# Five changed instruction orders on VectorE and ScalarE in a two-block float32 network

## What was changed

Five orders change; in four of them no instruction is added or taken away.

1. The first chunk's states are copied by ScalarE, one copy of 128 x 512 for two heads in place of two copies of 128 x 256 by VectorE. It stands in steps 39 and 41 behind `split_hi(m + 4)`. VectorE keeps the second chunk's addition and waits for the copy.
2. In the first two steps of `ups`, VectorE evacuates the unit and splits the weight before it applies the head norm of blocks 6 and 7.
3. In `wo`, ScalarE makes `memh` and the squares ahead of `split_hi`, and VectorE makes `meml` and the sum ahead of its wait for the unit.
4. In `xk`, VectorE makes the low operand and the sum of squares ahead of its wait for the unit.
5. In `residual` after `lo` alone, three weight splits instead of two stand behind the loop.

```diff
                     split_hi(m + 4)
+                    if m - 1 in CHUNK_AT:
+                        for update in CHUNK_AT[m - 1]:
+                            if update < 2:
+                                name = f"u{update}"
+                                act.wait_ge(misc_ready, R[name] + 1)
+                                act.activation(state[0][:, 2 * update:2 * update + 2, :],
+                                               mix[:, BANK[name], :].rearrange("p (a b) -> p a b", a=2), ACT.Copy)\
+                                    .then_inc(misc_free, 1)
...
-            units_loop("wo", after_wo)
+            u0 = UNITS["wo"][0]
+            with act.Fori(0, 2) as i:
+                for j in range(4):
+                    after_wo(i, j)
+                    split_hi(u0 + j + 4, 4 * i)
...
-            def residual(phase, norm, T):
+            def residual(phase, norm, T, late=2):
...
                     if m < KB - 2:
-                        split_lo(u0 + m + 4)
+                        if m < KB - late:
+                            split_lo(u0 + m + 4)
                         operand_lo(norm, m, T, e0 + m)
...
-                for m in range(KB - 2, KB):
+                for m in range(KB - late, KB):
                     split_lo(u0 + m + 4)
...
                             name = f"u{update}"
+                            if c == 0:
+                                continue
                             dve.wait_ge(misc_ready, R[name] + 1)
                             for h in (2 * hp, 2 * hp + 1):
                                 u = mix[:, BANK[name], 256 * (h % 2):256 * (h % 2) + 256]
-                                if c == 0:
-                                    ins = dve.tensor_copy(state[0][:, h, :], u)
-                                else:
-                                    dve.wait_ge(misc_free, R[f"u{2 * (c - 1) + hp}"] + 1)
-                                    ins = dve.scalar_tensor_tensor(...)
+                                dve.wait_ge(misc_free, R[f"u{2 * (c - 1) + hp}"] + 1)
+                                ins = dve.scalar_tensor_tensor(...)
...
             for m in range(8):                     # ups
-                if m < 2:
-                    gla_norm(6 + m)
                 dve.wait_ge(unit_done, u0 + m + 1)
                 dve.scalar_tensor_tensor(out=sg1[:, m, :], ...).then_inc(evacuated[m % 4], 1)
+                if m < 2:
+                    split_lo(u0 + m + 4)
+                    gla_norm(6 + m)
...
-                split_lo(u0 + m + 4)
+                if m >= 2:
+                    split_lo(u0 + m + 4)
...
             for m in range(KB):                    # wo: memh wait, meml and add_squares moved up to here
-                dve.wait_ge(unit_done, u0 + m + 1)
-                h = hT[:, m, META:T2]
-                dve.tensor_tensor(h, acc[:, m % 4, 0:T1], h, ALU.add).then_inc(evacuated[m % 4], 1)
-                split_lo(u0 + m + 4)
                 dve.wait_ge(memh_ready, m + 1)
...
             for m in range(KB):                    # xk
+                operand_lo("xattn", m, T1, KB * OPER["xattn"] + m)
+                add_stream_squares("xattn", m, T1)
                 dve.wait_ge(unit_done, u0 + m + 1)
...
-                operand_lo("xattn", m, T1, KB * OPER["xattn"] + m)
-                add_stream_squares("xattn", m, T1)
...
-            residual("lo", "mlp1", T1)
+            residual("lo", "mlp1", T1, late=3)
```

More of the change, by code:

```diff
@@ L1817, in _ @@
                                 u = mix[:, BANK[name], 256 * (h % 2):256 * (h % 2) + 256]
-                                if c == 0:
-                                    ins = dve.tensor_copy(state[0][:, h, :], u)
-                                else:
-                                    dve.wait_ge(misc_free, R[f"u{2 * (c - 1) + hp}"] + 1)
-                                    ins = dve.scalar_tensor_tensor(out=state[c][:, h, :], in0=state[c - 1][:, h, :],
-                                                                   scalar=dec[:, h, c:c + 1], in1=u,
-                                                                   op0=ALU.mult, op1=ALU.add)
+                                dve.wait_ge(misc_free, R[f"u{2 * (c - 1) + hp}"] + 1)
+                                ins = dve.scalar_tensor_tensor(out=state[c][:, h, :], in0=state[c - 1][:, h, :],
+                                                               scalar=dec[:, h, c:c + 1], in1=u,
+                                                               op0=ALU.mult, op1=ALU.add)
                             ins.then_inc(misc_free, 1)
@@ L2016, in _ @@
                     add_squares(memsq, m, T1, memsq_ready, 0, msum_ready, 0)
+                dve.wait_ge(unit_done, u0 + m + 1)
+                h = hT[:, m, META:T2]
+                dve.tensor_tensor(h, acc[:, m % 4, 0:T1], h, ALU.add).then_inc(evacuated[m % 4], 1)
+                split_lo(u0 + m + 4)
             inverse_rms("mem", T1, (P, P), dst=rstdm)
```

## The computation

```python
# first block
h = h + hybrid_mixer(rmsnorm(h))        # SSD scan + gated linear attention (GLA), merged, then @ w_o
h = h + mem_cross_attention(rmsnorm(h, norm_xattn), rmsnorm(mem, norm_mem))
h = h + swiglu(rmsnorm(h))
# GLA, in 4 chunks of 64 tokens, 4 heads, state 128 x 256 a head
U = einsum('bclhd,bclhv->bchdv', k_h, vc)            # one update a chunk
state_1 = U_0;  state_(c+1) = state_c * dec_c + U_c  # what chunk c+1 starts from
o = rmsnorm(o, norm_g)                               # a norm a head
# second block, 16 meta tokens ahead of the 256
h = h + stick_breaking_mixer(...); h = h + sq_relu_mlp(...)
h = h + rglru_mixer(...);          h = h + sq_relu_mlp(rms_norm(h, norm_mlp))
```

## Where the time went without the edit

| | |
|---|---|
| median of 3 runs | 1177.02 us (1176.98 to 1177.11) |
| span of the profiled execution | 1175.6 us |
| the same execution's own time | not taken apart from the runs; with the median it has 1.4 us around its span |
| TensorE busy | 1160.9 us, 99% |
| VectorE busy | 839.4 us, 71% |
| ScalarE busy | 678.9 us, 58% |
| GpSimd busy | 46.6 us, 4% |
| weight transfers | 366 of 512.0 KB, 3.7 us to landing |

### Its profile

How to read it: one execution, slowest core, us unless ns; L and a number is a source line. 1 busy time by engine, 2 the same in 40 slices (tenths; PEclk the granted TensorE clock), 3 DMA queues, 4 the chain that set the end, 5 groups by cost and what they waited for, 6 DMA issues and landing times.

```text
span 1175.6 us, 25261 instructions
## 1 busy us (share of the span) xinstructions
PE 1160.9 (99%) x9580; PEld 1140.0 (97%) x9580; DVE 839.4 (71%) x1249; ACT 678.9 (58%) x1029; POOL 46.6 (4%) x68
## 2 busy tenths in 40 slices
PE   8999999999999999999999999999999999999997
PEld 8999899999999999999999999999999999999997
DVE  7998767987856877776667748666545898776453
ACT  6755547656535666655556647656444777665442
POOL 2002311400000000000000000000000000000000
PEclk9999999999999999999999999999999999999998
DMA  6655434566553565656553426555565545666561
GB/s 226 190 174 175 128 107 143 183 225 187 164 159 126 164 201 190 191 185 189 180 152 113 123 73 209 176 171 190 190 180 170 160 144 165 212 182 193 182 194 54
DMA packets 56775, 197.51 MB, mean 168 GB/s; under 512 B 7153, under 2 KB 9457, under 8 KB 56577
## 3 DMA queue, kind: packets, MB, share of 16 engines
q1 hardware_dynamic: 54480, 193.68, 53.8%
q10 hardware_dynamic: 2224, 2.84, 0.8%
HBM read 195.45 MB, written 1.05 MB: 167 GB/s over the span
## 4 chain that ended last, share of the span: by engine, by line
PE 85%; DVE 9%; ACT 4%; issue 2%; DMA 0%; DVEq 0%; ACTq 0%
PE acc L482 14%; PE acc L483 14%; PE acc L488 14%; PE acc L476 11%; PE acc L478 11%; PE acc L477 11%; DVE wlo L1670 3%; ACT whi L1163 1%; PE acc L541 1%; PE acc L542 1%; PE acc L545 1%; PE mix L822 1%; PE mix L803 1%; DVE softp L2166 1%; DVE sp L2156 1%
## 5 line engine op out<-in xcount | busy, mean ns | idle before, releaser
L1670 DVE TENSOR_TENSOR wlo<-raw,whi 128x1024 fp32r<-128x1024 f32 x366 | 448.7, 1229 | 180.0 <-ACT whi L1163 179.8
L1163 ACT ACTIVATE whi<-raw 128x1024 fp32r<-128x1024 f32 x366 | 385.2, 1057 | 317.7 <-PE acc L488 158.5
L482 PE MATMUL acc<-xh,whi 128*128 128x256 f32 (+1 forms) x1448 | 358.2, 285 | 0.0
L483 PE MATMUL acc<-xl,whi 128*128 128x256 f32 (+1 forms) x1448 | 353.7, 282 | 0.0
L482 PEld LDWEIGHTS acc<-xh,whi 128*128 128x128 f32 x1448 | 271.8, 188 | 2.9 <-issue 2.3
L483 PEld LDWEIGHTS acc<-xl,whi 128*128 128x128 f32 x1448 | 272.7, 188 | 0.3
L488 PE MATMUL acc<-xh,wlo 128*128 128x256 f32 (+1 forms) x1448 | 202.2, 282 | 0.0
L478 PE MATMUL acc<-hh,wlo 128*128 128x256 f32 (+1 forms) x688 | 194.4, 283 | 0.0
L476 PE MATMUL acc<-hh,whi 128*128 128x256 f32 (+1 forms) x688 | 194.3, 282 | 0.0
L477 PE MATMUL acc<-hl,whi 128*128 128x256 f32 (+1 forms) x688 | 194.1, 282 | 0.0
L488 PEld LDWEIGHTS acc<-xh,wlo 128*128 128x128 f32 x1448 | 185.2, 188 | 0.0
(11 more groups left out here) (397 smaller groups left out, 1572.1 us busy)
## 6 DMA issues: line engine op xcount, KB each, us to landing
raw<-w SPq DMA_DIRECT2D x366, 512.0 KB, 3.7
hT<-xT SPq DMA_DIRECT2D x2, 512.0 KB, 6.3
mem<-memT ACTq DMA_DIRECT2D x1, 1024.0 KB, 7.3
rgw<-w ACTq DMA_DIRECT2D x2, 512.0 KB, 4.9
out<-hT SPq DMA_DIRECT2D x4, 128.0 KB, 2.5
out<-hT ACTq DMA_DIRECT2D x4, 128.0 KB, 2.8
xdt<-wsmall SPq DMA_DIRECT2D x1, 192.0 KB, 7.0
pr<-par ACTq DMA_DIRECT2D x1, 114.0 KB, 4.4
```

The source lines that it names most:

```text
L482: nc.tensor.matmul(dst, whi[:, slot, n, :], rh, start=first, stop=False)
L483: nc.tensor.matmul(dst, whi[:, slot, n, :], rl, start=False, stop=False)
L1163: act.activation(whi[:, j, :, :].rearrange("p k c -> p (k c)"), raw[:, j, :], ACT.Copy)\
L1670: dve.tensor_tensor(wlo[:, j, :, :].rearrange("p k c -> p (k c)"), raw[:, j, :], whi[:, j, :, :].rearrange("p k c -> p (k c)").bitcast(F32 ...
```

## Timing with the edit

New time over old: 1.0044, so close to no change.

The changed kernel takes 1182.97 us (median of 5 executions, 1182.07 to 1183.95); the kernel before, beside it on the same chip, took 1177.11. The ratio is 1.0044 [1.0034, 1.0055]: slower by 0.44%, which is small but clear of no change, and some 5.2 us on the 1177.02 shown (1182.2). The profiled execution took 1183.95, with a span of 1182.0.

The account below looks back on a forecast made before the run. TensorE, with 99% of the span, was taken as the bound, so only its waits count. Gains of 2.38 against a cost of 4.40 gave +2.02; one clock fall of 1.5 made +3.5, or 1180.5 us, range 1178.5 to 1182.3.

Parts of the forecast that it names:

- The order behind edit 1: At `decay_row` after units 39 and 41, additions wait for ScalarE's copy behind the split: 2.20 us later each, 4.40 together.
- one of two: After units 39 and 41, one of the two pauses was taken to make TensorE's clock fall, adding 1.5 us.
- The price of a fall: Time lost to the slow clock behind a pause, taken from the kernel's start: 1.5 us, bounds 0 and 3.0 for both.
- the rival of two falls: The clock falls behind both pauses, after units 39 and 41: 1182.0 us; chance 15%.
- a pause of 2.25: At the kernel's start, from 6.05 to 8.30, PE did next to nothing for 2.25 us and the clock stayed 1.00.
- no fall here: Neither pause, after unit 39 or 41, costs the clock: 1179.0 us; as a rival, chance 30%.
- The four gains: PE waits removed or cut: 0.80 at `ups`, 0.52 at `xk`, 0.58 at `xq`, 0.48 at `up1`; 2.38 us together.
- The sum: Over the whole kernel, gains of 2.38 against a cost of 4.40: +2.02 us, 1179.0; with one clock fall 1180.5.
- A new wait that eats the gains: In `xk`'s first steps or `ups`, a new wait leaves half the gains, 1.19, without a clock fall: 1180.2 us; chance 9%.
- The faster case: At `decay_row`, ScalarE's copy comes in time and both 0.64 us pauses go too: 1173.4 us; chance 6%.

Follow-up runs that it names:

- e4: The changed kernel with ScalarE's state copies moved ahead of the split of unit m + 4 in steps 39 and 41; 1173.41 us, ratio 0.9969.
- e1: The kernel before with only the first chunk's state copies moved to ScalarE behind the split, the other four edits undone; 1185.96 us, ratio 1.0073.
- e5: The changed kernel run once more, with no edit; 1182.59 us, ratio 1.004.
- e6: The changed kernel with the copy of `u1` ahead of its split and that of `u0` still behind; 1178.08 us, ratio 1.000.
- e3: The changed kernel with eleven 128 x 128 matmuls, results unused, put in front of each of the two `decay_row`s; 1178.88 us, ratio 1.0014.
- e7: e4 plus, in the last three steps of the residual of `lo`, each unit's addition ahead of the previous unit's low part; 1173.03 us, ratio 0.9956.
- e2: The changed kernel with VectorE copying the states as before, the other four edits kept; 1174.5 us, ratio 0.9974.

## Looking back

### Why the prediction was right, and where a size was off

**The order behind edit 1: right, with one term small.** The split starts 0.10 after the unit's end, the copy 0.96 after that, it takes 0.58, the additions 0.87, and PE follows after 0.15, each as predicted. Only the hand-over from ScalarE to VectorE was 145.30 - (144.61 + 0.58) = 0.11 instead of 0.03, and much the same in step 41. So edit 1 costs 2 x 2.29 = 4.58 in waiting, not 4.40, and each pause is 2.77 + 0.16 = 2.93 us, not 2.84. That ScalarE's place in the order is the cause is shown by e4; that edit 1 alone carries the loss, by e1.

**The clock: right in kind, short in number.** The step that failed is "one of two". The price of a fall, 1.5 from the start of the kernel, was measured at 1.53 and 1.49 here, 1.54 and 1.53 in e1, 1.52 twice in e5, 1.51 in e6. But both pauses fell in the two profiles of the change and in that of e1, so the term is 3.0 where the forecast had 1.5. This is the rival of two falls at 1182.0, which I had put at 15% because a pause of 2.25 had passed without one. That pause at the start was no good witness: in e1 and e5, with 2.22 and 2.06 us of it, the clock did fall behind it. The nearest row had been seen in one execution only, and came out either way in others. Weighing one row against another as evens was reasonable; not asking whether each row would repeat was the mistake.

The Trainium skill (TensorE: Matmul & The Clock Gate, section Why this matters for your kernels) warns of idle gaps between bursts of matmuls of a length that these pauses stay just under. Taken as a limit, that would have had no fall here, and 1179.0; the stretches at 0.50 behind seven pauses in four profiles decide against it. In its main sense, that a gap between bursts of matmuls is what costs the clock, e3 agrees: the gap filled, no fall.

**Edits 2 to 5: right, in sum slightly small.** The four gains are 0.88, 0.61, 0.68 and 0.42, together 2.6 against 2.38. In `ups`, `xk` and `xq` the excess over the predicted 0.80, 0.52 and 0.58 is 0.1 each: the first matmul behind a wait has a longer record (0.36 to 0.39 in the earlier trace rows, 0.28 without a wait), and in `ups` the next one in before started 0.20 us after it, at 231.90, instead of 0.11 to 0.12, which my sum left out. In `up1` the gain is 0.42 against 0.48: 0.34 was left of the wait (0.18 of idle time and 0.16) where I had 0.32, and the passing to and fro with ScalarE is the cause, as e7 shows.

**The sum.** With the measured terms it is 4.58 + 3.0 - 2.6 = +5.0, or 1182.0; the lowest of the change's ten executions is 1182.07. What lies above that in the two profiled ones are the two things of the last section, the slower pace in the one and a fall at the start in the other; for the other eight, which were not traced, this is not shown. On the prediction's own scale the result is 1182.2. That is not the forecast of 1180.5 but the rival of two falls, and only 0.1 under the upper end of the range. The range held because it had been drawn to take that rival in; that it held by so little is luck, since what the start and the last MLP do in an execution is worth more than a microsecond.

**The rivals.** A new wait that eats the gains is excluded by e2. The faster case, ScalarE's copy in time, was priced at 1173.4 and is e4: 1173.41. It did not come about in the change, for the reason that the prediction gave.

### What to carry to other kernels

Before work is moved to an engine that looks idle, ask what the instruction ahead of it waits for: here ScalarE had 2.70 us to spare, but they lay ahead of a wait for the very unit that the moved work had to beat, and one place further up the same copy was free. A pause of TensorE is to be priced twice, once as the wait and once as the clock behind it (here 1.5 us behind each of the seven traced pauses of 2.9, and nothing behind those of 0.5 us of idle time in before), and filling it with matmuls that do nothing useful can be worth more than it costs, as in e3. A row from one execution that is to decide between two cases should be looked for in several executions.

### What the runs showed of the hardware that was not expected

**A second pace at full clock.** In the profiles of the change and of e6, matmuls of the last MLP follow each other at 117.78 ns on average, at a granted clock of 1.00; in before and in e1, e2, e3, e4, e5 and e7 at 116.67 (the counts of 1445 and 1460 in 170 us above show it). It begins in `up1` and lasts to the end, worth 1.5 to 1.7 us. As the same kernel has both (the change and e5), it belongs to the execution and not to the program. What sets it is open. Groups of executions that stand 1.7 us above the rest, as two of e3's ten at 1180.5 and 1180.6 against 1178.8, with the same granted clock, may be the same thing.

**The start of the kernel comes out either way.** Ahead of the matmul at 8.3 to 8.7 us TensorE stands still. That pause was 2.24 us in before, 2.18 in e3 and 2.52 in e4, and the clock behind it stayed at 1.00. It was 2.22 in e1 and 2.06 in e5, and the clock was 0.50 from about 8.7 to 12.0. In the change, e2, e6 and e7 it was only 1.1 to 1.6 us, and no fall followed. First the row of e1, then that of the change:

```profile
8.74 0.55 PE L476 MATMUL acc<-xh,whi 128*128 128x256 f32 x1 [2.22 <-DVE xl L1685]
```

```profile
8.55 0.36 PE L476 MATMUL acc<-xh,whi 128*128 128x256 f32 x1 [1.48 <-DVE xl L1689]
```

So of five pauses of 2.1 to 2.5 us two were followed by a fall, and their length does not sort them; up to there the kernels are the same. In those two the matmuls ahead of the pause ended at 6.5 us, in the other three at 6.0 to 6.2; whether that decides it is open. By the first line of the table e1 and e5 had lost 1.3 and 1.2 us more there than the change.
